# One hybrid encoder layer on one core: 21 of 64 top-16 selections computed in the last stage instead of the routing stage

## What was changed

Tile by tile, the selections of heads 1 to 7 of the three middle tiles (21 of 64) leave the routing stage. TensorE still computes their scores there, into a bank of PSUM of their own; ScalarE copies them to SBUF, and a DMA stores them in DRAM (128 KB each). Beside each pair of the first tiles stand now three selections, or two beside every third pair. In the last stage the scores of head h + 1 are loaded while head h is worked on, and VectorE makes the selection of (h + 1, tile) in three pieces between the steps of unit (h, tile), after steps 3, 13 and 23. The softmax of the middle tiles' gates moves too: the exponentials to ScalarE in the last stage, and the division into the weights. The loop over heads of SyncE and the one of VectorE are unrolled. The selection itself is put into a class and keeps its instructions.

```diff
--- before.py
+++ after.py
...
+class TopK:
+    def __init__(self, nc, st, iota):
+        self.nc, self.iota, self.chain = nc, iota, None
+        self.key_top = st.sb("key_top", [P, 2, TOPK])
+        self.key_pos = st.sb("key_pos", [P, 2, TOPK], U32)
+        self.key_pos_f = st.sb("key_pos_f", [P, 2, TOPK])
+        self.cand = st.sb("cand", [P, TOPK, TOPK])
+        self.top_pos = st.sb("top_pos", [P, TOPK], U32)
+        self.pos_half = st.sb("pos_half", [P, 2, TOPK], U32)
+        self.pos_half_f = st.sb("pos_half_f", [P, 2, TOPK])
+        self.one_hot = st.sb("one_hot", [P, 2, TOPK, TOPK])
+        spare = self.one_hot[:, :, :, :].rearrange("p a b c -> p a (b c)")
+        self.rest, self.cand_rest = spare[:, :, 0:N_KEYS], spare[:, 0, :]
+        self.picked = st.sb("picked_here", [P, 2, TOPK])
+    def keys(self, scores, scores_read, read):
+        v, chain, key_top, key_pos, rest = self.nc.vector, self.chain, self.key_top, self.key_pos, self.rest
+        for p in range(2):
+            last = v.max(key_top[:, p, 0:8], scores[:, p, :])
+        chain.step(last)
+        for p in range(2):
+            v.max_index(key_pos[:, p, 0:8], key_top[:, p, 0:8], scores[:, p, :])
+        for p in range(2):
+            last = v.match_replace(rest[:, p, :], key_top[:, p, 0:8], scores[:, p, :], NEG)
+        last.then_inc(scores_read, 1)
+        chain.engine.wait_ge(scores_read, read)
+        for p in range(2):
+            last = v.max(key_top[:, p, 8:16], rest[:, p, :])
+        chain.step(last)
+        for p in range(2):
+            v.max_index(key_pos[:, p, 8:16], key_top[:, p, 8:16], rest[:, p, :])
+    def pairs(self, top):
+        v, chain, key_top, cand, cand_rest = self.nc.vector, self.chain, self.key_top, self.cand, self.cand_rest
+        chain.step(v.tensor_tensor(cand[:, :, :], key_top[:, 0, :].unsqueeze(2).to_broadcast([P, TOPK, TOPK]),
+                                   key_top[:, 1, :].unsqueeze(1).to_broadcast([P, TOPK, TOPK]), ALU.add))
+        cand_f = cand[:, :, :].rearrange("p a b -> p (a b)")
+        v.tensor_copy(self.key_pos_f[:, :, :], self.key_pos[:, :, :])
+        chain.step(v.max(top[:, 0:8], cand_f))
+        v.max_index(self.top_pos[:, 0:8], top[:, 0:8], cand_f)
+        chain.step(v.match_replace(cand_rest, top[:, 0:8], cand_f, NEG))
+        chain.step(v.max(top[:, 8:16], cand_rest))
+        chain.step(v.max_index(self.top_pos[:, 8:16], top[:, 8:16], cand_rest))
+    def decode(self, expert, picked=None):
+        v, chain, one_hot, pos_half, pos_half_f = self.nc.vector, self.chain, self.one_hot, self.pos_half, self.pos_half_f
+        picked = self.picked[:, :, :] if picked is None else picked
+        over = [P, TOPK, TOPK]
+        v.tensor_scalar(pos_half[:, 0, :], self.top_pos[:, :], 4, None, ALU.logical_shift_right)
+        chain.step(v.tensor_scalar(pos_half[:, 1, :], self.top_pos[:, :], 15, None, ALU.bitwise_and))
+        chain.step(v.tensor_copy(pos_half_f[:, :, :], pos_half[:, :, :]))
+        for p in range(2):
+            last = v.tensor_tensor(one_hot[:, p, :, :], pos_half_f[:, p, :].unsqueeze(2).to_broadcast(over),
+                                   self.iota[:, 0:TOPK].unsqueeze(1).to_broadcast(over), ALU.is_equal)
+        chain.step(last)
+        for p in range(2):
+            last = v.tensor_tensor(one_hot[:, p, :, :], one_hot[:, p, :, :],
+                                   self.key_pos_f[:, p, :].unsqueeze(1).to_broadcast(over), ALU.mult)
+        chain.step(last)
+        chain.step(v.tensor_reduce(picked, one_hot[:, :, :, :], AX.X, ALU.add))
+        return v.scalar_tensor_tensor(expert, picked[:, 0, :], float(N_KEYS), picked[:, 1, :], ALU.mult, ALU.add)
...
-    each = len(others) // len(own)
-    assert each * len(own) == len(others)
-    batches = [own[:1]] + [own[n + 1:n + 2] + others[each * n:each * (n + 1)] for n in range(len(own))]
+    mids = range(FIRST_TILES, TILES - DENSE_TILES)
+    others = [(t, 0) for t in mids] + [(t, h) for t in dense for h in range(PEER_HEADS)]
+    late = [(t, h) for h in range(1, PEER_HEADS) for t in mids]
+    batches = [own[:1]]
+    ahead, behind = list(others), list(late)
+    for n in range(len(own)):
+        few = n % 3 == 2
+        batches.append(own[n + 1:n + 2] + ahead[:2 - few] + behind[:1 + few])
+        ahead, behind = ahead[2 - few:], behind[1 + few:]
+    assert not ahead and not behind
     order = [head for batch in batches for head in batch]
     place = {head: r for r, head in enumerate(order)}
+    rank = {head: r for r, head in enumerate(head for head in order if head not in late)}
+    late_rank = {head: r for r, head in enumerate(head for head in order if head in late)}
+    assert list(late_rank) == late
...
+            for j in range(len(late)):
+                sp.wait_ge(late_copied, j + 1)
+                sp.dma_start(dram["scores"][j, :, :], late_copy[j % 2][:, :, :].rearrange("p a b -> p (a b)")).then_inc(late_stored[j % 2], 16)
+                if j == len(late) * 3 // 4:
+                    sp.wait_ge(normed, 1)
+                    sp.dma_start(out_rows[0:P, :], x_tile[:, 0, :]).then_inc(stored, 16)
+            sp.wait_ge(normed, FIRST_TILES)
+            sp.dma_start(out_rows[P:2 * P, :], x_tile[:, 1, :]).then_inc(stored, 16)
             sp.wait_ge(stored, 16 * FIRST_TILES)
+            for r in range(2):
+                sp.wait_ge(late_stored[r], 16 * ((len(late) + 1 - r) // 2))
...
+                if head in late:
+                    j = late_rank[head]
+                    at_least(pe, late_copied, j - 1)
+                    scores = late_ps[j % 2]
+                else:
+                    j = rank[head]
+                    at_least(pe, scores_read, j - SCORE_RING + 1)
+                    scores = score_ps[j % SCORE_RING]
                 for p in range(2):
-                    last = nc.tensor.matmul(score_ps[r % SCORE_RING][:, p, :], q_t[:, p, :], keys_t[:, p, :],
-                                            start=True, stop=True)
-                last.then_inc(scored, 1)
+                    last = nc.tensor.matmul(scores[:, p, :], q_t[:, p, :], keys_t[:, p, :], start=True, stop=True)
+                last.then_inc(late_scored if head in late else scored, 1)
...
+                if r > 0 and order[r - 1] in late:
+                    act.wait_ge(late_scored, late_rank[order[r - 1]] + 1)
+                elif r > 0:
+                    act.wait_ge(scored, rank[order[r - 1]] + 1)
                 nc.scalar.activation(q_t[:, :, :], q_ps[:, :, :], ACT.Copy).then_inc(q_copied, 1)
+                if head in late:
+                    j = late_rank[head]
+                    act.wait_ge(late_scored, j + 1)
+                    at_least(act, late_stored[j % 2], j // 2 * 16)
+                    nc.scalar.activation(late_copy[j % 2][:, :, :], late_ps[j % 2], ACT.Copy).then_inc(late_copied, 1)
...
+                top_k.keys(score_ps[r % SCORE_RING], scores_read, r + 1)
+                top_k.pairs(top)
...
-                topk(heads[1])
-                for head in heads[2:]:
+                for head in heads[1:]:
...
+            def load_scores(h, m):
+                at_least(sp, scores_read, (h - 2) * MID_TILES + m + 1)
+                sp.dma_start(score_now[m][:, :, :].rearrange("p a b -> p (a b)"),
+                             dram["scores"][(h - 1) * MID_TILES + m, :, :]).then_inc(scores_in[m], 16)
+            for m in range(MID_TILES):
+                load_scores(1, m)
...
-            with sp.Fori(1, PEER_HEADS) as h:
+            for h in range(1, PEER_HEADS):
                 for e in range(PER_ROUND):
                     load(h, e)
+                    if e in (0, 1, 7) and h + 1 < PEER_HEADS:
+                        load_scores(h + 1, (0, 1, 7).index(e))
...
+            def exponentials(h):
+                act.wait_ge(lessened, (h + 1) * MID_TILES)
+                at_least(act, weighed, h * MID_TILES)
+                for m in range(MID_TILES):
+                    nc.scalar.activation(gate_e[:, m, :], routes["top"][:, FIRST_TILES + m, bass.ds(h * TOPK, TOPK)], ACT.Exp,
+                                         accum_out=gate_z[:, m:m + 1]).then_inc(gated, 1)
...
+                    if e == 1:
+                        exponentials(h)
...
+            def topk_keys(h, m):
+                n = (h - 1) * MID_TILES + m
+                dve.wait_ge(scores_in[m], 16 * h)
+                top_k.keys(score_now[m], scores_read, n + 1)
+            def topk_pairs(h, m):
+                top_k.pairs(top_of(h, m))
+            def topk_decode(h, m):
+                chain.step(top_k.decode(routes["expert"][:, FIRST_TILES + m, h * TOPK:(h + 1) * TOPK]))
+                lessen(h, m)
...
+                dve.wait_ge(gated, n + 1)
+                chain.step(v.reciprocal(gate_r[:, m:m + 1], gate_z[:, m:m + 1]))
                 dve.wait_ge(gelu_ready, n + 1)
```

(117 more changed lines are left out.)

## The program it belongs to

```python
D_MODEL, SEQ, N_KEYS, PEER_HEADS, PEER_TOPK = 1024, 1024, 128, 8, 16

def peer(x, w_q, sub_keys, u_tab, v_tab):
    ...
    q = (xt @ w_q).reshape(T, PEER_HEADS, 2, PEER_QDIM // 2)
    s = jnp.einsum('thpd,pnd->thpn', q, sub_keys, preferred_element_type=jnp.float32)
    sc, idx = lax.top_k(s, PEER_TOPK)
    cand = (sc[:, :, 0, :, None] + sc[:, :, 1, None, :]).reshape(T, PEER_HEADS, -1)
    cand_idx = (idx[:, :, 0, :, None] * N_KEYS + idx[:, :, 1, None, :]).reshape(T, PEER_HEADS, -1)
    top_sc, top_pos = lax.top_k(cand, PEER_TOPK)
    experts = jnp.take_along_axis(cand_idx, top_pos, axis=-1)
    gates = jax.nn.softmax(top_sc, axis=-1)
    ...
    def block(args):
        xb, eb, gb = args
        act = jax.nn.gelu(jnp.einsum('ted,td->te', u_tab[eb], xb), approximate=False)
        return jnp.einsum('te,ted->td', gb * act, v_tab[eb])
    ...
```

## Where the time went without the edit

| what | value |
|---|---|
| time, median of 3 runs | 3886.88 us (3883.87 to 3890.72) |
| the profiled execution, time | 3890.68 us |
| its span in the trace | 3888.9 us |
| mean granted TensorE clock | 0.925 |
| TensorE matmul busy | 3403.0 us, 88% |
| VectorE busy | 2497.4 us, 64% |
| ScalarE busy | 743.5 us, 19% |
| GpSimd busy | 1488.5 us, 38% |
| DMA, moved over the span | 926.36 MB, 238 GB/s |

### One profiled run, no edit

One profiled execution on the slowest core, in us unless ns is written; L12 is line 12 of the kernel. 1 busy time (PEld: TensorE's weight loads), 2 busy tenths in 40 slices (PEclk: granted clock), 3 DMA queues, 4 the chain that ended last, 5 costly groups with the idle time before them and its releaser, 6 DMA issues. The chain is left out here.

```text
span 3888.9 us, 37654 instructions
## 1 busy us (share of the span) xinstructions
PE 3403.0 (88%) x12149; PEld 2009.3 (52%) x12149; DVE 2497.4 (64%) x5241; ACT 743.5 (19%) x1673; POOL 1488.5 (38%) x1296
## 2 busy tenths in 40 slices
PE   8999896959997648889778956599999999999995
PEld 3544464646666525555455545455555555555552
DVE  3210485552114499999999769676676767666677
ACT  0010474322102111212122257500000000000000
POOL 0000000000000156676666625365555555555554
PEclk9899997879998879999899977699999999999997
DMA  3010000021112668888888868999999999999995
GB/s 113 22 44 22 2 1 1 1 67 42 49 38 87 218 233 298 322 313 292 296 310 309 304 204 286 335 387 390 398 389 389 397 389 396 389 395 389 389 396 226
DMA packets 375445, 926.36 MB, mean 238 GB/s; under 512 B 29701, under 2 KB 163589, under 8 KB 375305
## 3 DMA queue, kind: packets, MB, share of 16 engines
q0 software_dynamic: 184320, 671.17, 46.0%
q1 hardware_dynamic: 190984, 253.43, 18.7%
HBM read 890.94 MB, written 33.55 MB: 238 GB/s over the span
## 5 line engine op out<-in xcount | busy, mean ns | idle before, releaser
L653 PE MATMUL experts_h_ps<-all_mix_t,experts_g_build 128*128 128x384 f32 x2048 | 683.5, 487 | 22.7 <-DMA experts_g_build<-gates_by_expert 22.7
L661 PE MATMUL experts_y_ps<-experts_g_build,experts_weighed_e 128*128 128x512 f32 x1536 | 680.2, 592 | 0.1
L164 POOL DMA_INDIRECT route_u_rows<-in_u,route_expert x256 | 303.3, 1185 | 840.7 <-DVE route_expert L322 709.1
L215 PE MATMUL route_y_ps<-route_v_rows,route_diag 128*128 128x512 f32 x1024 | 482.7, 630 | 118.5 <-DMA route_v_rows<-in_v,route_expert 118.5
L590 POOL DMA_INDIRECT experts_u_rows<-in_u,experts_expert_now x384 | 431.3, 1123 | 400.2 <-DVE experts_dots L773 286.4
L590 POOL DMA_INDIRECT experts_v_rows<-in_v,experts_expert_now x384 | 451.7, 1176 | 315.6 <-DVE experts_acc L782 215.1
L773 DVE CUSTOM_DVE_ANT_0 experts_u_rows<-experts_u_rows,experts_x_mid 128x1024 f32<-128x1024 f32 x384 | 467.0, 1223 | 150.0 <-DMA experts_u_rows<-in_u,experts_expert_now 146.3
L653 PEld LDWEIGHTS experts_h_ps<-all_mix_t,experts_g_build 128*128 128x128 f32 x2048 | 390.1, 191 | 322.6 <-issue 62.3
L782 DVE SCALAR_TENSOR_TENSOR experts_acc<-experts_v_rows,experts_weight,experts_acc 128x1024 f32<-128x1024 f32 x384 | 492.8, 1283 | 33.5 <-DMA experts_v_rows<-in_v,experts_expert_now 21.1
L661 PEld LDWEIGHTS experts_y_ps<-experts_g_build,experts_weighed_e 128*128 128x128 f32 x1536 | 291.8, 190 | 340.7 <-issue 306.1
L215 PEld LDWEIGHTS route_y_ps<-route_v_rows,route_diag 128*128 128x128 f32 x1024 | 204.5, 204 | 366.2 <-issue 366.0
(11 more groups left out here) (244 smaller groups left out, 3848.0 us busy)
## 6 DMA issues: line engine op xcount, KB each, us to landing
experts_g_build<-in_u_t SPq DMA_DIRECT2D x128, 512.0 KB, 7.2
experts_g_build<-in_v SPq DMA_DIRECT2D x128, 512.0 KB, 9.7
gates_by_expert<-experts_g_build SPq DMA_DIRECT2D x6, 4096.0 KB, 30.5
experts_g_build<-gates_by_expert SPq DMA_DIRECT2D x64, 384.0 KB, 8.3
proj_w<-in_w_in SPq DMA_DIRECT2D x6, 2048.0 KB, 7.5
merge_w_raw<-in_w_in SPq DMA_DIRECT2D x16, 512.0 KB, 5.8
route_w_q<-in_w_q SPq DMA_DIRECT2D x8, 1024.0 KB, 12.8
experts_u_rows<-in_u,experts_expert_now POOLq DMA_INDIRECT x384, 9.2
```

What stands on the lines that cost most here:

```text
L164: nc.gpsimd.indirect_dma_start(rows[:, :], None, table, bass.IndirectOffsetOnAxis(ap=routes["expert"][:, t, at:at + 1], axis=0)).then_inc( ...
L215: last = nc.tensor.matmul(y_ps[c][:, :], diag[:, s % DIAG_RING, :], v_rows[(n * TOPK + s) % V_RING][:, c * HALF:(c + 1) * HALF], start=(n ...
L653: last = nc.tensor.matmul(h_ps[e % 2][:, 0:N_DENSE], u_e(e, k), x1t[:, k, DENSE_START:SEQ], start=(k == 0), stop=(k == KT - 1))
L661: last = nc.tensor.matmul(y_ps[t][c][:, :], weighed_e[e % 2][:, t * P:(t + 1) * P], v_e(e, c), start=False, stop=final)
```

## Forecast, written ahead of the run

VectorE was taken to bound the routing stage, with gathering next at about 49 us a pair, and TensorE the dense part. The terms -72 + 17 + 10 = -45 us gave 3842 us, range 3795 to 3885.

## On the chip

The edit hardly moved the run time (+0.46%).

The changed kernel is slower: 3906.13 us median against 3890.72 us for the kernel before, run beside it, a ratio of 1.0046 with a 95% interval of 1.0034 to 1.0058. That is about 15 us where 45 us less was forecast.

What follows compares the result with a forecast made beforehand.

Steps and rivals of the forecast that it cites:

- VectorE is the limit of the routing stage; with 1.31 selections less a pair, gathering takes over at 49 us a pair: Routing stage: VectorE, busy 95.08 of 100 us, sheds 11 us a pair; gathering then limits; 72 us less in all.
- The starting point: Routing stage: one pair takes 53.8 us before the change, from 208 dot products, 13 of the 16 pairs, in 700 us.
- The bound from bandwidth: Routing stage: a pair gathers 16.8 MB, at most 353 GB/s at a DMA share of 1.00, so 47.5 us.
- Of 26 us of selections in the building of the gates, 17 show: Last stage, building of the gates: three selections (26 us) meet a VectorE busy 36 to 49.94 of 50 us; 17 us added.
- Eighteen selections fall beside the dense part, TensorE stays the limit, 10 us allowed: Dense part: 155 us of selections raise VectorE to about 0.83 busy; 10 us allowed for gathers that VectorE delays.
- The feared shared limit of VectorE, gathers and TensorE: Dense part, in the case for a slower kernel: all three pace it together, so a third of 155 us shows, +52 us.
- The prediction's own case for a slower kernel: Whole kernel: -30 routing stage, +20 gates, +52 dense part, so +42 us, 3929 us; chance of slower 0.11.

## Looking back

### Why the prediction was wrong

It was wrong in direction, above all by one step: it took VectorE for the one limit of the routing stage and the gathers' bandwidth for the next. In that stage, VectorE, GpSimd, TensorE and ScalarE work through 16 pairs of tile and head.

**"VectorE is the limit of the routing stage; with 1.31 selections less a pair, gathering takes over at 49 us a pair" (72 us less): the step that failed.** The cause of the outcome is that a second limit lay exactly beside VectorE. A ring through four engines' queues took 54 us a pair, before and after: weights of pair n on VectorE, 6 dot products of n + 1, the last gathers of u, the gathers of v behind them in GpSimd's queue, TensorE's sums, ScalarE's 16 diagonals, the gelu of n + 1 behind those, the weights of n + 1. VectorE went from 566 to 453 us busy in 600, and the pairs from 55.1 to 55.0 us; of the freed time 107.5 us became waiting for that gelu. The stage lost 10.8 us and not 72, mostly in its first pair (58.5 to 50.3 us), where only selections stood ahead of the weights. The starting point was a little off too: 53.8 us a pair came from counting 208 dot products in a window of 700 us, and from one pair's start to the next the trace has 55.1 us. With one link cut (the weights formed after 8 dot products of the next pair) the changed kernel took 3846.14 instead of 3906.13 us, at 50.6 us a pair. The same cut in the kernel before left a pair at 54.3 us, now by VectorE alone. Relieving either limit alone gave 0.1 us (VectorE) and 0.8 us a pair (the ring); relieving both gave 4.5. Without the two pairs that also finish the first tile, the three gains are 0.0, -0.1 and 3.7 us. About 1.6 to 2.9 us of a turn of the ring go with a lower granted clock of TensorE: ahead of each pair's sums TensorE waited 3.7 to 11.1 us for rows of v, and the first 16 matmuls behind that wait took 8.7 to 10.0 us, against 7.1 us in 5 of 14 turns of the changed kernel with the link cut, behind waits of 1.2 to 2.3 us. No run separates the clock's part of the gain from the rest.

**The bound from bandwidth.** The sum used 16.8 MB a pair at 353 GB/s, 47.5 us, as if the gathers were issued without a break. As a bound it is not shown: the kernel before moves 392 GB/s over 1100 us of its dense part, and at that rate a pair's rows would take about 43 us (an estimate). As a forecast it left out what GpSimd waits for. The changed kernel moved 308 GB/s from 1500 to 2100 us, the kernel before 306. The changed kernel with the weights formed later moved 334 GB/s at a DMA share of 0.92 and took 50.6 us a pair; TensorE was busy for 0.91 of that stretch, and which of the two holds it there stays open.

**What the trace of before already showed.** VectorE's wait for the gelu was only 1.1 us in 600 us, but it came six times in eleven pairs, each time at most 0.2 us: a queue that reaches a wait just as it opens, turn after turn, is paced by something else or tied with it. GpSimd waited for VectorE's dot products 32.9 us in 11 waits, once a pair, and TensorE for rows of v 68.8 us in 11 waits, once a pair too. The Trainium skill, page "Perfetto Trace Analysis", section "Identifying the Most-Contended Engine", names the engine with the highest occupancy as the one to optimize first, and takes VectorE's occupancy as a fair measure of how near it is to its roofline. Here that rule pointed at VectorE, at 0.94, and the runs differ from it: taking a fifth of VectorE's work away (566 to 453 us) left the pairs at 55 us until the ring was cut too.

**"Of 26 us of selections in the building of the gates, 17 show": right in kind, mis-sized.** 25.7 us showed, all of it. The selections sit between one-hot rows that go through two buffers to ScalarE and TensorE, and VectorE's waits there were 16 short ones of at most 2.2 us, 13.9 us in all. After the change they were still 13.6 us, so the pieces of selection, about 3 us each, did not fill them. With the three selections put back into the routing stage the building took 257.8 instead of 286.6 us and the kernel 3881.39 us.

**"Eighteen selections fall beside the dense part, TensorE stays the limit, 10 us allowed": right, the allowance was not needed.** VectorE rose from 768 to 900 us in 1100, TensorE stayed at 1100 of 1100 at full clock, and the dense part with the finish took 1365.2 instead of 1365.4 us. The feared shared limit of VectorE, gathers and TensorE was not there.

The sum so became -11 + 26 - 0 = +15 us, where -72 + 17 + 10 = -45 was forecast. The prediction's own case for a slower kernel (+42 us) left 30 us of gain in the routing stage, which was still too much, and put a loss of 52 us in the dense part, which did not come.

### What to carry to other kernels

Before work is moved off an engine that is 95% busy, follow one turn of the loop from its last instruction back to itself, through every queue, and write its length beside the engine's own work per turn: here both were 54 us, and relieving one alone was worth next to nothing. Look where in an in-order program an instruction waits for the slowest of the others (here the weights, ahead of the next dot products); moving it behind work that is ready cuts the ring, and here only then did VectorE's freed time count. Where the freed work goes, ask whether the waits there are long enough to hold it: 14 waits of about 1 us each between double-buffered steps held nothing of it, and an engine with 30% of slack beside a saturated TensorE held all.

### What the runs showed of the hardware

GpSimd's issue of a gather is often slower while VectorE's dot products run. In the changed kernel's trace the instruction takes 0.94 us, but mostly 1.99 us beside the dot products, with a pitch of 2.29 us, which is twice their pitch of 1.145 us:

```profile
1707.57 0.93 POOL L243 DMA_INDIRECT route_u_rows<-in_u,route_expert  x1 [0.30 <-issue]
...
1712.34 1.99 POOL L243 DMA_INDIRECT route_u_rows<-in_u,route_expert  x1 [0.30 <-issue]
1714.63 1.99 POOL L243 DMA_INDIRECT route_u_rows<-in_u,route_expert  x1 [0.30 <-issue]
...
1727.92 0.94 POOL L243 DMA_INDIRECT route_v_rows<-in_v,route_expert  x1 [0.30 <-issue]
...
1731.44 1.99 POOL L243 DMA_INDIRECT route_v_rows<-in_v,route_expert  x1 [0.30 <-issue]
```

In this turn of the ring (54.1 us from 1708.71 us) seven of the nine gathers issued beside dot products are slowed so, by 0.7 to 1.05 us each; those at 1726.68 and 1727.92 us, at 0.94 us, are not. Of these 7 us, 3.9 stand ahead of the first gather of v; the rest falls where TensorE was already summing without a gap. From 1400 to 2160 us, 87 of 134 issues with over half a microsecond of dot products beside them took over 1.6 us, and of 301 with none beside them the longest took 1.19 us. The Trainium skill, page "SBUF — State Buffer", section "SBUF: two separate sides", says that GpSimd is locked out of the port pair that it shares with VectorE, and cannot write descriptors, while VectorE runs an instruction in a 2-port performance mode; it says that a VectorE instruction with two inputs in SBUF, as the dot product has, takes the pair only against a GpSimd operation that reads SBUF. The trace agrees in what it shows, gather issues at a pitch of two dot products; that these hold the port was not tried by a run of its own, and neither was how much of the 54 us would go with gathers issued by another queue.

A wait of TensorE costs more than its own length. In one turn of the ring TensorE had waited 5.5 us for rows; its granted clock was then 0.55 of full speed over the next 5 us, near the lower of its two levels (1.2 and 2.4 GHz), and 16 matmuls took 9.26 us; 14 us later, at 1.00, 16 took 7.03 us.
